# Plain fp32 products for the projections of the normalised input, the pool's mixing and the latent queries

**Profile.** The page is one execution under the profiler, slowest core; times in us unless marked ns, Lnnn a source line. Parts: engine busy times, 40 slices in busy tenths (PEclk is TensorE's granted clock), DMA queues, the critical chain, the costliest instruction groups (busy, mean ns, idle before and its releaser), DMA issues.

```text
span 664.2 us, 10754 instructions; the slowest of 8 cores (656.4 to 664.2 us)
## 1 busy us (share of the span) xinstructions
PE 548.2 (83%) x4087; PEld 500.3 (75%) x4087; DVE 478.2 (72%) x1013; ACT 347.4 (52%) x618; POOL 144.4 (22%) x94
## 2 busy tenths in 40 slices
PE   4698759868774867579899999786999999999993
PEld 4698756547674755367678888686999999999991
DVE  3699887988988897789876773227766666666665
ACT  3466347865543574535554653344555555555544
POOL 1011252002750311200400000360223232222211
PEclk9799889989986997579999999796999999999997
DMA  8962030041201000000300000052555565656611
GB/s 256 273 192 93 30 98 0 1 126 35 65 33 32 1 2 0 1 0 1 96 0 1 2 1 1 33 172 64 164 193 177 191 186 169 194 184 190 189 66 64
DMA packets 18851, 59.38 MB, mean 89 GB/s; under 512 B 2928, under 2 KB 4848, under 8 KB 18672
## 3 DMA queue, kind: packets, MB, share of 16 engines
q1 hardware_dynamic: 18800, 58.70, 28.5%
HBM read 57.65 MB, written 1.05 MB: 88 GB/s over the span
## 4 chain that ended last, share of the span: by engine, by line
PE 53%; DVE 25%; ACT 6%; issue 4%; DVEq 0%; ACTq 0%
PE ps L535 10%; PE ps L537 9%; PE ps L536 9%; PE ps L887 9%; DVE junk L1439 5%; PE ps L704 4%; PE ps L797 3%; PE ps L814 2%; PE ps L815 2%; DVE cnt L1450 2%; DVE prob L1665 2%; DVE above L1483 1%; PE ps L707 1%; ACT ps L1029 1%; DVE rank L1557 1%
## 5 line engine op out<-in xcount | busy, mean ns | idle before, releaser
L470 POOL TENSOR_TENSOR wL<-wraw,wH 128x1024 fp32r<-128x1024 f32 x42 | 103.2, 2465 | 377.1 <-ACT wH L923 325.3
L923 ACT ACTIVATE wH<-wraw 128x1024 fp32r<-128x1024 f32 x86 | 89.0, 1054 | 50.9 <-PE ps L537 47.2
L535 PE MATMUL ps<-h2H,wL 128*128 128x260 f32 x352 | 100.7, 286 | 6.6 <-DVE h2L L1736 6.6
L537 PE MATMUL ps<-h2H,wH 128*128 128x260 f32 x352 | 100.4, 285 | 0.0
L536 PE MATMUL ps<-h2L,wH 128*128 128x260 f32 x352 | 100.3, 285 | 0.0
L704 PE MATMUL ps<-junk,identB 128*128 128x128 bf16 x544 | 44.9, 245 | 33.6 <-DVE junk L1439 33.5
L535 PEld LDWEIGHTS ps<-h2H,wL 128*128 128x128 f32 x352 | 66.9, 190 | 7.0 <-issue 6.9
L704 PEld LDWEIGHTS ps<-junk,identB 128*128 128x128 bf16 x544 | 37.1, 110 | 42.1 <-DVE junk L1439 41.5
L537 PEld LDWEIGHTS ps<-h2H,wH 128*128 128x128 f32 x352 | 67.2, 191 | 0.0
L536 PEld LDWEIGHTS ps<-h2L,wH 128*128 128x128 f32 x352 | 67.1, 191 | 0.0
L561 PE MATMUL ps<-wckR,xraw 128*128 128x192 f32 x256 | 49.6, 353 | 18.0 <-DVE wckR L1273 9.6
(11 more groups left out here) (341 smaller groups left out, 1441.8 us busy)
## 6 DMA issues: line engine op xcount, KB each, us to landing
wraw<-in_w_up SPq DMA_DIRECT2D x44, 512.0 KB, 4.2
wraw<-in_w_down SPq DMA_DIRECT2D x22, 512.0 KB, 3.7
xraw<-in_x_keys SPq DMA_DIRECT2D x16, 512.0 KB, 9.5
wraw<-in_w_in SPq DMA_DIRECT2D x12, 512.0 KB, 5.0
wraw<-in_w_o SPq DMA_DIRECT2D x8, 512.0 KB, 3.3
xq<-in_xq SPq DMA_DIRECT2D x1, 1168.0 KB, 14.0
wckR<-in_w_ck SPq DMA_DIRECT2D x1, 768.0 KB, 6.8
invc<-in_inv_count SPq DMA_DIRECT2D x1, 520.0 KB, 6.8
```

The source lines that it names most:

```text
L470: G_.tensor_tensor(part_lo(u), raw(u), f(part_hi(u)), ALU.subtract).then_inc(w_lo_pool, 1)
L535: T.matmul(out, aL, bH, start=start, stop=False)
L537: return T.matmul(out, aH, bH, start=False, stop=stop)
L923: A.activation(part_hi(u), raw(u), ACT.Copy).then_inc(w_hi, 1)
```

**Timings so far.**

- time of three runs: 667.26 us median (665.79 to 667.72)
- the profiled execution's own time: 665.98 us
- its span, slowest core: 664.2 us (cores 656.4 to 664.2)
- granted TensorE clock of the cores: 0.918 to 0.947, dies 0.929 and 0.925
- busy, share of the span: PE 83%, weight loads 75%, DVE 72%, ACT 52%, POOL 22%
- DMA: 59.38 MB, mean 89 GB/s

**Computes.**

```
h = RMSNorm(x)
[q | c_kv | q_idx | k_idx | w_idx | u_pool] = h @ W_in
A: index scores of 8 heads, top 256 keys per query, attention over the latent keys (8 heads, latent 128)
   q_lat = q @ w_uk ; o = softmax(q_lat . c - slope * distance) . c ; o @ w_uv
B: trailing means of u_pool over windows 2, 4, 8, 16 minus u_pool, times w_pool per group, times pool_scale
x = x + concat(A, B) @ W_o
x = x + (silu(gate) * up) @ w_down      (up-projection of 2 x 2816, depthwise convolution of width 3)
y = RMSNorm(x)
```

**Patch.** The input of all own projections is one plain fp32 tile `hF`, written by DVE where `sqq` was; `hH`, `hL`, the halves of `wkw`, of w_uk, of w_pool, of the pooled channels and of q are gone, as are the halves of all twelve W_in units. Each triple of products becomes one plain fp32 product on the raw operands. A raw slot of a W_in unit is free for reloading when its unit has been multiplied (before: when its halves were made). ACT makes the high halves of the first three W_o units in one piece behind the side work; before, they were made during the search.

```diff
-        (hH, hL), (_, *mix_norm), ...
+        (hF,), (_, *mix_norm), ...
...
-            return (u_ready, n + 1) if n < 4 else (stage_hi, n - 3)
+            return (u_ready, n + 1) if n < 4 else (q_ready, n - 3) if n < 8 else (stage_hi, n - 7)
...
                 if u == 0:
-                    sp.wait_ge(small_lo, 3)
-                if u >= NRAW:
+                    sp.wait_ge(small_scaled, 1)
+                    sp.wait_ge(small_lo, 1)
+                if u >= NRAW and u - NRAW < UNIT_O:
+                    sp.wait_ge(unit_done, u - NRAW + 1)
+                elif u >= NRAW:
                     sp.wait_ge(*low_of(u - NRAW))
...
-            pool.wait_ge(h_hi, 1)
-            G_.tensor_tensor(hL[:, 0:4], sqq[:, 0:4], f(hH[:, 0:4]), ALU.subtract).then_inc(h_lo, 1)
-            weight_lows(UNIT_Q)
...
-                weight_lows(UNIT_Q + m + 1)
-            for m in range(4):
-                pool.wait_ge(p_hi, m + 1)
-                G_.tensor_tensor(pL[:, m], uT[:, m, :, POOL_HALO:], f(pH[:, m]), ALU.subtract).then_inc(p_lo, 1)
...
-            pe.wait_ge(h_lo, 2)
-            pe.wait_ge(wk_lo, 1)
+            pe.wait_ge(hf_ready, KT)
+            pe.wait_ge(kw_loaded, 16)
...
-                wh, wl = next_unit()
+                w = next_raw()
                 out = ps[:, m, 0:NS].rearrange("p (s n) -> p s n", s=2)
                 for k in range(KT):
-                    ins = three(out, wh[:, k], wl[:, k], own(hH, k), own(hL, k), k == 0, k == KT - 1)
+                    ins = T.matmul(out, w[:, k], own(hF, k), start=(k == 0), stop=(k == KT - 1))
...
-                                ins = three(bank[:, 0:NU_COLS], wh[:, k], wl[:, k], hH[:, k], hL[:, k], k == 0, k == KT - 1)
+                                ins = T.matmul(bank[:, 0:NU_COLS], w[:, k], hF[:, k], start=(k == 0), stop=(k == KT - 1))
...
-                        pe.wait_ge(p_lo, m + 1)
-                        three(bank[:, 0:NS], wpH[:, m], wpL[:, m], pH[:, m].rearrange("p s n -> p (s n)"),
+                        pe.wait_ge(pooled, m + 1)
+                        T.matmul(bank[:, 0:NS].rearrange("p (s n) -> p s n", s=2), wpF[:, m], uT[:, m, :, POOL_HALO:],
...
-                        three(bank[:, 0:NS], ukH[r, m // 2], ukL[r, m // 2], qH[r, m // 2], qL[r, m // 2],
-                              True, True).then_inc(pj_full, 1)
+                        T.matmul(bank[:, 0:NS], ukF[r, m // 2], qF[r, m // 2], start=True, stop=True).then_inc(pj_full, 1)
...
                 act.wait_ge(unit_done, u + 1)
-                weight_highs(u + 1 + NHL)
+                if u >= UNIT_O:
+                    weight_highs(u + 1 + NHL)
...
-                    act.wait_ge(hf_ready, KT)
-                    A.activation(hH[:], sqq[:], ACT.Copy).then_inc(h_hi, 1)
...
-                        V.scalar_tensor_tensor(sqq[:, k], xq[:, k].rearrange("p s n -> p (s n)"), gm[:, k:k + 1],
+                        V.scalar_tensor_tensor(hF[:, k], xq[:, k].rearrange("p s n -> p (s n)"), gm[:, k:k + 1],
...
-                    V.tensor_tensor(hL[:, 4:8], sqq[:, 4:8], f(hH[:, 4:8]), ALU.subtract).then_inc(h_lo, 1)
```

More of the change, by code:

```diff
@@ L274, in low_of, with has_high, has_raw @@
             s = w_lo_pool if by_pool(u) else w_lo_dve
-            return s, sum(by_pool(v) == by_pool(u) for v in range(u + 1))
+            return s, sum(by_pool(v) == by_pool(u) for v in range(UNIT_O, u + 1))
+        def has_high(u):
+            return w_hi, u - UNIT_O + 1
+        def has_raw(u):
+            return w_loaded[u % NRAW], 16 * (u // NRAW + 1)
         def ffn_unit(i, part):
@@ L454, in _ @@
             step, lows = Count(), Count()
+            lows.up(UNIT_O)
             G_ = nc.gpsimd
@@ L466, in weight_lows @@
                         continue
[L467 to L468 removed]
+                    pool.wait_ge(*has_high(u))
+                    if u >= UNIT_O + NHL:
                         pool.wait_ge(unit_done, u - NHL + 1)
@@ L473, in _ @@
             G_.memset(ones[:], 1.0).then_inc(ones_made, 1)
[L474 to L484, removed]
-            pool.wait_ge(h_hi, 1)
-            G_.tensor_tensor(hL[:, 0:4], sqq[:, 0:4], f(hH[:, 0:4]), ALU.subtract).then_inc(h_lo, 1)
-            weight_lows(UNIT_Q)
+            G_.iota(kpos[:], pattern=[[1, SEQ]], base=0, channel_multiplier=0).then_inc(ones_made, 1)
+            pool.wait_ge(small_hi, 1)
+            G_.tensor_tensor(uvL[:], uvR, f(uvH[:]), ALU.subtract).then_inc(small_lo, 1)
             pool.wait_ge(invc_loaded, 16)
@@ L543, in next_unit, with next_raw @@
                 return part_hi(u), part_lo(u)
+            def next_raw():
+                u = uc.n
+                uc.up()
+                pe.wait_ge(*has_raw(u))
+                return raw(u)
             pe.wait_ge(ones_made, 1)
@@ L608, in _ @@
             for k in range(KT):
-                ins = three(out.rearrange("p (s n) -> p s n", s=2), wkwH[:, k], wkwL[:, k], own(hH, k), own(hL, k), k == 0, k == KT - 1)
+                ins = T.matmul(out.rearrange("p (s n) -> p s n", s=2), wkwR[:, k], own(hF, k), start=(k == 0), stop=(k == KT - 1))
             ins.then_inc(kw_full, 1)
@@ L974, in _ @@
             for t in range(NT):
-                if t == 2:
-                    act.wait_ge(kw_loaded, 16)
-                    A.activation(wkwH[:], wkwR[:], ACT.Copy).then_inc(wk_hi, 1)
                 tokens_squared(t)
@@ L1055, in side_work @@
                     if kind == "q":
-                        stage_out(n, 1.0, qH[:, m])
-                        if m == 1:
-                            for k in range(4):
-                                if k % 2 == 0:
-                                    yield
-                                act.wait_ge(pooled, k + 1)
-                                A.activation(pH[:, k], uT[:, k, :, POOL_HALO:], ACT.Copy).then_inc(p_hi, 1)
+                        A.activation(qF[:, m], pj_bank(n)[:, 0:NS], ACT.Copy).then_inc(q_ready, 1)
                     if kind == "pool":
@@ L1334, in _ @@
                 key_tile(t)
-                if t == 2:
-                    dve.wait_ge(wk_hi, 1)
-                    V.tensor_tensor(wkwL[:], wkwR[:], f(wkwH[:]), ALU.subtract).then_inc(wk_lo, 1)
                 if t == 3:
```

68 lines of the change are left out of this document (26 added, 42 removed).

**After the run.** Change in run time: -4.1%.

| | before | after |
|---|---|---|
| time, median of 6 executions each on the same chip | 666.97 us (664.8 to 667.7) | 639.2 us (four of them 638.6 to 639.5) |
| ratio | | 0.9586, 95% interval 0.9563 to 0.961 |
| profiled execution: span of the slowest core | 664.2 us | 637.0 us (cores 632.7 to 637.0) |
| granted clock of the cores | 0.918 to 0.947 | 0.943 to 0.955 |
| busy: PE, DVE, ACT, POOL | 83%, 72%, 52%, 22% | 85%, 71%, 52%, 16% |

What follows compares the result with a forecast made beforehand. PE's waits for halves and POOL's holds of DVE bound the front; DVE, with PE close behind, bounds the search. Front -16.2 and search -9.2 give -25.4 from 665.98: 641 us, own range 636 to 647, stated range 631 to 651.

Steps and rivals of the forecast that it cites:

- low half: Search, 15 periods from 213.62 us: eight `pL` and `qL` subtractions go, -1.9, first round pays 0.8; -1.1 us.
- front, up to the first full index score: Start to first index score needing all queries: PE's waits for halves and POOL's holds of DVE go; -16.2 us.
- high half: Search, 14 periods from 149.11 us: five POOL weight subtractions go, losses fall from 13.3 to 5.5; -7.8 us.
- third turn: Front, PE after its last key tile: starts at 68.5 us, not 73.5, without waiting for DVE's key sum.
- the 72 columns: Front, PE behind the third turn: start at 69.5 us instead of 75.05.
- last turn: Front, PE behind unit 0: at 76.6 us instead of 85.68, the scaled keys ready 0.7 earlier.
- small low halves: Front, 32 to 36 us: three POOL subtractions held DVE for 2.9 us, one stays; -1.5 us, between 0 and -2.
- sums: High half: POOL's 18 window sums between the weight subtractions stay and still cost 3.0 us in all.
- three-step rounds: High half: rounds with three u steps need 1.7 us on PE against 1.61; 0.1 each in eight rounds, 1.0.
- The rival in which they take the place of the weight subtractions: Search: window sums meet DVE's masks whole, 14 us instead of 3, in part; search saves 0 to 3, time 649; 15%.
- "more goes" rival: Search: PE idles less, slow stretches vanish, sums fall into gaps; up to -10 more, about 631; 12%.
- The two rules: Skill rules weighed: DVE or POOL starting second waits the other's whole instruction; no fast fp32 weight load, costing most front gain.

Runs made afterwards that it cites:

- e8: Kernel after the change, with POOL's eighteen window sums cut from 260 to 290 columns to 8: 633.28 us, ratio 0.9523.
- e5: Kernel before the change, with the three products of each pool mixing and each latent query issued twice: 663.32 us, ratio 0.9974.
- e1: Kernel after the change, with five unused weight-sized POOL subtractions put back into the search: 646.79 us, ratio 0.9751.
- e2: Kernel before the change, POOL's low halves of the twelve W_in units cut to 8 columns, still three products a step: 644.72 us, ratio 0.9691.
- e4: Kernel after the change, with 21 unread PE products in three idle stretches (ahead of the search, in its first round, between the halves): 635.04 us, ratio 0.9545.
- e7: As e4, with 62 short unread products in four later stretches: 638.5 us, ratio 0.9593.
- e11: Same kernel as e7, measured again: 633.94 us, ratio 0.9519.
- e10: Same kernel as e4, measured again together with e8 and e9: 635.69 us, ratio 0.9549.
- e9: Kernel after the change, unaltered, measured once more as base for e8 and e10: 638.55 us, ratio 0.9595.

**Why the prediction held, and where it was off.**

It said 641 us, 631 to 651; measured were 639.2 and, again, 638.6. The mechanism was the one forecast, waits for POOL's subtractions. Two terms of the sum missed, in opposite directions: the first count, which it left out, and the low half, which it put 4.7 us too small.

| term | predicted | measured, slowest core |
|---|---|---|
| front, up to the first full index score | -16.2 | -15.9 |
| first count of the search | 0 | +1.1 |
| high half | -7.8 | -7.1 |
| between the halves | -0.3 | -0.4 |
| low half | -1.1 | -5.8 |
| first exponential | -25.4 | -28.0 |

**The front.** By its own steps: third turn at 68.5 (69.33 measured), the 72 columns at 69.5 (70.23), last turn at 76.6 (77.25) with PE the later arm, end of unit 3 at 88.7 (88.69), first full score at 90.5 (90.84). The small low halves gave 1.0, not 1.5: key tile 12 starts at 56.99, before 57.96. From the last turn on the lateness was made up, mainly because the small transposes took 0.2 us and not 0.6; that the fourth unit's end is right to 0.01 is luck. The prediction named three of PE's waits and not the one of 5.14 us at 94.85, the longest; the sum has it all the same, as it puts DVE unheld and ready at 87.8. 0.44 us for a product of 260 columns held to the hundredth, with a new weight each time, where the earlier trace rows had only the same weight.

**The first count** was left out of the sum. The first fold now meets u products at 1.2 GHz. From the masks' start (123.63, before 139.56) to the first count it takes 3.60 us, before 2.48, and the granted clock in that stretch is 0.58, before 1.00. That is no matter of one core: on the median core it is 3.66 and 2.48. The fold on PE, before and after:

```profile
140.42 1.34 PE L704 MATMUL ps<-junk,identB 128*128 128x128 bf16 x16
```

```profile
124.85 1.91 PE L698 MATMUL ps<-junk,identB 128*128 128x128 bf16 x16
```

**The high half.** Predicted losses 5.5: sums 3.0, clock 1.5, three-step rounds 1.0. Measured 6.2: sums 4.6 (e8), clock 1.3 (one period of 4.00; on six of the eight cores there is no such period, and the high half is 43.0 to 43.3), three-step rounds nothing (e8: 1.59 us of steps in a window of 1.61, where I had 1.7), and the odd round 0.35. The sums were priced from one clean round and multiplied; the 1.0 that the three-step rounds did not cost hid most of the 1.6. The rival in which they take the place of the weight subtractions (14 us) is out by e8.

**The low half** is the step that was off. For `pL` and `qL` I took 1.9, and the rounds that hold them give 1.8. The first round is 3.14 where it was 3.92, while I had it 0.8 longer; on the median core it is 0.8 longer, 3.85 where it was 3.02, and the slowest core after is one of two whose slow round came earlier, in the high half. And three late rounds of 3.74 to 3.77 and one of 3.13 became 2.76 to 2.87: -3.2, by the clock alone (e5: same triples, more of them, the same 2.8). The prediction counted four such rounds over 3.7 us; there were three. This is the part of the "more goes" rival that came true. Its argument against, that the latent queries give PE little to do either way, was wrong: a little more is enough. I also read the term from the slowest core only. On the median core, which ran most of its late rounds at full clock already, the low half gives 1.6, not far from 1.1, and the whole span 24.2, not far from 25.4. So the sum fits the typical core better in the low half, and what is timed is the core with the most slow rounds. But the nearness of the two totals is partly chance: on the median core the stretch up to the second count gives 13.6 where the sum had 16.2, and the high half 8.5 where it had 7.8.

**The end of the search.** ACT's high halves were hidden with 1.9 us to spare, forecast 1.5. From there on the slowest core gives back 0.8 of 28.0 us: 0.4 more in the attention and 0.6 in the feed-forward part, where the chain passes POOL's low halves and loads, less 0.2 between them. On the median core it is 1.2, with 0.9 in the attention. The prediction had these stages unchanged; the cause is open.

**The two rules.** In e1 DVE's masks start at 152.12, in the middle of a POOL subtraction that has 1.23 us to run, and take 0.97 us longer than undisturbed. The Trainium skill, "SBUF — State Buffer", section "Who interferes with whom", has the engine that issues second wait for the first one's whole instruction. The row agrees in the main: most of what POOL had left was added. How often they meet is the kernel's matter: eighteen sums of some 0.8 us cost 4.6 together, a third of the 14 that meeting DVE each time would cost. PE's rows have a new fp32 weight, and 260 columns of work with it, every 0.44 us. The Trainium skill, "TensorE: Matmul & The Clock Gate", section on the weight-path modes, has the fast weight load off for such input. The loads lay under the products all the same: 0.44 is what the earlier trace rows show with the same weight, so the rule changed nothing here.

**What to carry to other kernels.**

A split product pays for its halves on engines that the chain of waits hardly names: twenty of the 28 us here were waits for POOL's subtractions, by DVE beside them or by PE for their results (e2). PE's own price for the plain product, 0.44 to 0.49 us against 0.36 to 0.40, cost nothing in the search, as long as it fitted the window between two folds. In the front, where PE no longer waits, it is paid: 40 products at 0.08 more each, 3.2 us by these rows (an estimate), inside the 15.9 that the front gives net. When the metric is the slowest core, read the suspected rounds on all cores before pricing them: a clock that falls on some cores only is a term of the sum. And a few products that nothing reads, put where TensorE idles ahead of dense work, are worth trying last: e4 beats both kernels, at 635 us. How many is a matter to measure: 62 more of them (e7, e11) gave 1.7 us in six executions of ten, and the other four were 7 to 9 us slower than e4.

**What was not expected of the hardware.**

More work on TensorE made a kernel faster: doubling twelve small triples took 0.3% off (e5), and 21 unread products in idle stretches 2.9 us (e10 against e9), both with the granted clock of the stretch going to 0.98 to 1.00 from 0.78 to 0.94. Identical programs on eight cores of one execution differed by up to 4.2 us in the low half of the search (43.5 to 47.6), the three cores with the longest at a granted clock of 0.64 over its last four periods, where three others had 1.00. And in four of ten executions of e7 and e11 exactly one pair of neighbouring cores stood at 0.93 where the other six had 0.97 to 0.98, for 10 us of time.
